# Merge and feed-forward stages of a hybrid encoder layer joined without a barrier, with the last row sum on POOL

### Which function is being tuned?

```python
# one layer; b, t = batch and rows; past keys/values may be empty
xn = rms_norm(x, g_pre_mix)
proj = xn @ w_in
q, k, v, u, g_rnn, g_a, g_b = jnp.split(proj, list(SPLITS), axis=-1)
...
o = stick_breaking_attention(q, k_all, v_all, past_len)
y_a = o.reshape(b, t, D_ATTN) @ w_a_out
uc, conv_new = causal_conv(u, conv_past, w_conv, b_conv)
hseq, h_last = rg_lru(uc, h_past, w_r, b_r, w_i, b_i, lam)
y_b = (hseq * jax.nn.gelu(g_rnn)) @ w_b_out
mix = (jax.nn.sigmoid(g_a) * y_a + jax.nn.sigmoid(g_b) * y_b) @ w_o
x = x + rms_norm(mix, g_post_mix)
hf = jnp.square(jax.nn.relu(rms_norm(x, g_pre_ffn) @ w_up))
x = x + rms_norm(hf @ w_down, g_post_ffn)
return x, k, v, conv_new, h_last
```

### What does the change do?

The barrier between merge and feed-forward is taken out. For this, the buffers of the feed-forward are laid over ones of the merge stage: `facc` becomes 17 pieces that lie in `mTh`, `wo`, the sigmoid buffers and the gate weights, and `hT`, `wu` and `wd` lie in `OT_all`, `QT_all` and `HG_all`, as before. The weights of the second group are loaded once the last branch product is done. The transposes of the last three row tiles move from the end of the merge loop to behind the first three sets of up products, and PE waits for single row tiles. In the last group DVE scales a finished row tile two tiles late instead of one, and the sum with the loaded row moves from DVE to POOL, where the 17 sums stand behind POOL's whole loop of squares.

```diff
@@ -768,10 +768,11 @@
         es2 = contextlib.ExitStack()
         OT_all = sb(eso, "OT_all", [128, 4, NTOK], BF16)
         xnH = sb(eso, "xnH", [128, 8, NTOK], BF16)
-        wga = [sb(eso, f"wga{i}", [128, 8, 128], BF16) for i in range(2)]
-        wgb = [sb(eso, f"wgb{i}", [128, 8, 128], BF16) for i in range(2)]
-        wa = [sb(eso, f"wa{i}", [128, 4, 128], BF16) for i in range(2)]
-        wbt = [sb(eso, f"wbt{i}", [128, 4, 128], BF16) for i in range(2)]
+        wgs = sb(eso, "wgs", [128, 6144], BF16)
...
@@ -1100,22 +1101,33 @@
 
         chunks = [(c0, min(512, NTOK - c0)) for c0 in range(0, NTOK, 512)]
         NC = len(chunks)
-        esg = contextlib.ExitStack()
-        xt = [sb(esg, f"xt{i}", [128, D]) for i in range(2)]
...
-        es6 = contextlib.ExitStack()
         mTh = sb(es6, "mTh", [128, 8, NTOK], BF16)
         wo = sb(es6, "wo", [128, 8, D], BF16)
-        sga = [sb(es6, f"sga{i}", [128, 512]) for i in range(2)]
-        sgb = [sb(es6, f"sgb{i}", [128, 512]) for i in range(2)]
+        sgs = sb(es6, "sgs", [128, 4, 512])
...
         xfb = [sb(es6, f"xfb{i}", [128, D], BF16) for i in range(4)]
         junk2 = sb(es6, "junk2", [128, D], BF16)
+        rl = [sb(es6, f"rl{i}", [128, 512]) for i in range(2)]
+
 
         qflat = QT_all[:, :, :].rearrange("p a n -> p (a n)")
-        wu0 = qflat[:, 0:4096].rearrange("p (k n) -> p k n", k=8)
-        wd0 = qflat[:, 4096:8192].rearrange("p (f n) -> p f n", f=4)
+        hflat = HG_all[:, :, :].rearrange("p a n -> p (a n)")
+        oflat = OT_all[:, :, :].rearrange("p a n -> p (a n)")
+        wu = [w[:, 0:4096].rearrange("p (k n) -> p k n", k=8) for w in (qflat, hflat)]
+        wd = [w[:, 4096:8192].rearrange("p (f n) -> p f n", f=4) for w in (qflat, hflat)]
+        hT = [oflat[:, i * 2048:(i + 1) * 2048].rearrange("p (f n) -> p f n", f=4) for i in range(2)]
+        mflat = mTh[:, :, :].rearrange("p a n -> p (a n)").bitcast(F32)
+        oflat32 = wo[:, :, :].rearrange("p a n -> p (a n)").bitcast(F32)
+        sflat = sgs[:, :, :].rearrange("p a n -> p (a n)")
+        gflat = wgs[:, :].bitcast(F32)
+        facc = ([mflat[:, i * D:(i + 1) * D] for i in range(8)] + [oflat32[:, i * D:(i + 1) * D] for i in range(4)]
+                + [sflat[:, i * D:(i + 1) * D] for i in range(2)] + [gflat[:, i * D:(i + 1) * D] for i in range(3)])
 
         d_wo = signal("d_wo")
...
@@ -1184,7 +1196,7 @@
                 if mt == 2:
                     G.dma_start(out=wo[:], in_=w_o.rearrange("(kc p) n -> p kc n", p=128)).then_inc(d_wo.h, d_wo.up(0, 16))
                 if mt == 3:
-                    load_ffn(0, wu0, wd0)
+                    load_ffn(0, wu[0], wd[0])
 
...
@@ -1219,26 +1231,27 @@
 
             for x in (len(gates) - 2, len(gates) - 1):
                 T.wait_ge(v_yz.h, v_yz.at(("z", *gates[x])))
-            for tl in range(NOWN + LAG):
+            for tl in range(NOWN):
                 if tl == NOWN - 1:
                     T.wait_ge(v_mt.h, v_mt.at(gates[-1]))
-                if tl < NOWN:
-                    if tl >= 3:
-                        T.wait_ge(v_mix.h, v_mix.at(tl - 3))
-                    for half in range(2):
-                        for kc in range(8):
-                            ins = T.matmul(pair[tl % 3][:, half * 512:(half + 1) * 512], lhsT=mTh[:, kc, tl * 128:(tl + 1) * 128],
-                                           rhs=wo[:, kc, half * 512:(half + 1) * 512], start=kc == 0, stop=kc == 7)
-                    ins.then_inc(p_mix.h, p_mix.up(tl))
+                if tl >= 3:
+                    T.wait_ge(v_mix.h, v_mix.at(tl - 3))
+                for half in range(2):
+                    for kc in range(8):
+                        ins = T.matmul(pair[tl % 3][:, half * 512:(half + 1) * 512], lhsT=mTh[:, kc, tl * 128:(tl + 1) * 128],
+                                       rhs=wo[:, kc, half * 512:(half + 1) * 512], start=kc == 0, stop=kc == 7)
+                ins.then_inc(p_mix.h, p_mix.up(tl))
                 if tl >= LAG:
-                    tr = tl - LAG
-                    T.wait_ge(v_xb.h, v_xb.at(("f", tr)))
-                    if tr >= 2:
-                        T.wait_ge(v_xnf.h, v_xnf.at(("f", tr - 2)))
-                    for kc in range(8):
-                        ins = T.transpose(out=pts[tr % 2][:, kc * 128:(kc + 1) * 128], in_=xfb[tr % 4][:, kc * 128:(kc + 1) * 128],
-                                          identity=ident[:])
-                    ins.then_inc(p_tr.h, p_tr.up(("f", tr)))
+                    pe_row_transposes(tl - LAG)
+
+        def pe_row_transposes(tr):
+            T.wait_ge(v_xb.h, v_xb.at(("f", tr)))
+            if tr >= 2:
+                T.wait_ge(v_xnf.h, v_xnf.at(("f", tr - 2)))
+            for kc in range(8):
+                ins = T.transpose(out=pts[tr % 2][:, kc * 128:(kc + 1) * 128], in_=xfb[tr % 4][:, kc * 128:(kc + 1) * 128],
+                                  identity=ident[:])
+            ins.then_inc(p_tr.h, p_tr.up(("f", tr)))
 
         LAG = 3
...
@@ -1302,37 +1315,16 @@
                     V.tensor_copy(out=xnH[:, :, tr * 128:(tr + 1) * 128],
                                   in_=pts[tr % 2][:, :].rearrange("p (k n) -> p k n", k=8)).then_inc(v_xnf.h, v_xnf.up(("f", tr)))
 
-        sync_merge()
-        pool_merge()
-        pe_merge()
...
-        rl = [sb(es7, f"rl{i}", [128, 512]) for i in range(2)]
-        hT = [oflat[:, i * 2048:(i + 1) * 2048].rearrange("p (f n) -> p f n", f=4) for i in range(2)]
-        xt = [sb(es7, f"xty{i}", [128, D]) for i in range(2)]
-        gpf = sb(es7, "gpf", [128, D])
-        d_gpf = signal("d_gpf")
-        yjunk = sb(es7, "yjunk", [128, D], BF16)
-        taken.clear()
 
         groups = [(fg, ci) for fg in range(8) for ci in range(NC)]
         NG = len(groups)
...
-            load_ffn(1, wu[1], wd[1])
             for g, (fg, ci) in enumerate(groups):
                 c0, n = chunks[ci]
+                if g == 0:
+                    G.wait_ge(p_yz.h, p_yz.at(("z", 7, NC - 1)))
+                    load_ffn(1, wu[1], wd[1])
                 if ci == 1 and 1 <= fg < 7:
                     G.wait_ge(p_dn.h, p_dn.at(("end", fg - 1)))
                     load_ffn(fg + 1, wu[(fg + 1) % 2], wd[(fg + 1) % 2])
@@ -1343,12 +1335,16 @@
                         G.wait_ge(p_dn.h, p_dn.at(("group", g - 2)))
                     G.tensor_tensor(out=hT[g % 2][:, f4, 0:n], in0=rl[u % 2][:, 0:n], in1=rl[u % 2][:, 0:n],
                                     op=ALU.mult).then_inc(g_h.h, g_h.up(u))
+            for tl in range(NOWN):
+                pool_rows(tl)
 
         def pe_up(g):
             fg, ci = groups[g]
             c0, n = chunks[ci]
             if ci == 0:
                 T.wait_ge(d_wf[fg % 2].h, d_wf[fg % 2].at(("d", fg)))
+            if fg == 0:
+                T.wait_ge(v_xnf.h, v_xnf.at(("f", (c0 + n) // 128 - 1)))
             for f4 in range(4):
                 u = 4 * g + f4
                 ps = take(("u", u), a_relu, u)
...
@@ -1374,9 +1370,15 @@
                 p_dn.found[p_dn.name, ("end", fg)] = p_dn.n
 
         def pe_ffn():
+
+            taken.clear()
+            taken.extend([[(v_mix, NOWN - 2)], [(v_mix, NOWN - 2)], [(v_mix, NOWN - 1)], [(v_mix, NOWN - 1)]])
+            T.wait_ge(v_mix.h, v_mix.at(NOWN - 3))
             for g in range(NG + 1):
                 if g < NG:
                     pe_up(g)
+                if g < LAG:
+                    pe_row_transposes(NOWN - LAG + g)
                 if g >= 1:
                     pe_down(g - 1)
 
...
@@ -1426,7 +1428,7 @@
                     if fg > 0:
                         for half in range(2):
                             key = (fg, tl, half)
-                            dst = facc[:, tl, half * 512:(half + 1) * 512]
+                            dst = facc[tl][:, half * 512:(half + 1) * 512]
                             V.wait_ge(p_dn.h, p_dn.at(key))
                             if fg == 1:
                                 V.wait_ge(a_acc.h, a_acc.at((0, tl, half)))
...
@@ -1434,25 +1436,26 @@
                                 V.wait_ge(v_acc.h, v_acc.at((fg - 1, tl, half)))
                             V.tensor_tensor(out=dst, in0=dst, in1=bank[place["d", *key]], op=ALU.add).then_inc(
                                 v_acc.h, v_acc.up(key))
-                    if fg == 7 and tl >= 1:
-                        dve_rows(tl - 1)
+                    if fg == 7 and tl >= 2:
+                        dve_rows(tl - 2)
+            dve_rows(NOWN - 2)
             dve_rows(NOWN - 1)
 
         def dve_rows(tl):
             V.wait_ge(a_rstd.h, a_rstd.at(("y", tl)))
-            if tl == 0:
-                V.wait_ge(d_gpf.h, d_gpf.at(0))
-            V.scalar_tensor_tensor(out=facc[:, tl, :], in0=facc[:, tl, :], scalar=stat[tl % 4][:, 2:3], in1=gpf[:],
+            V.scalar_tensor_tensor(out=facc[tl], in0=facc[tl], scalar=stat[tl % 4][:, 2:3], in1=gts[:, GPOSTF, :],
```

(60 more changed lines are left out.)

### Where does the old version spend its time?

One profiled execution on the slowest core, in us unless ns is written; L12 is line 12 of the kernel. 1 busy time (PEld: TensorE's weight loads), 2 busy tenths in 40 slices (PEclk: granted clock), 3 DMA queues, 4 the chain that ended last, 5 costly groups with the idle time before them and its releaser, 6 DMA issues.

```text
span 2669.1 us, 41675 instructions; the slowest of 8 cores (2657.5 to 2669.1 us)
## 1 busy us (share of the span) xinstructions
PE 2051.5 (77%) x11298; PEld 847.5 (32%) x11298; DVE 1885.4 (71%) x3100; ACT 1756.0 (66%) x2445; POOL 458.6 (17%) x432
## 2 busy tenths in 40 slices
PE   3788888887267677677776767766999699999993
PEld 1334444344122222122221212212444244444441
DVE  1499999998468888988889898896444703343456
ACT  2477877777478999999999999996223542111132
POOL 4143333433400000000000000000110023333321
PEclk8898999988678998999999999898999999999996
DMA  9423333221361111111111111121732522232126
GB/s 179 122 68 111 119 119 95 92 87 56 43 117 44 40 42 43 36 41 40 37 40 37 40 36 41 40 85 48 99 36 74 172 64 32 40 56 33 32 64 189
DMA packets 133761, 185.99 MB, mean 70 GB/s; under 512 B 56608, under 2 KB 91424, under 8 KB 131488
## 3 DMA queue, kind: packets, MB, share of 16 engines
q1 hardware_dynamic: 85936, 148.46, 18.7%
q0 software_dynamic: 47600, 34.87, 9.3%
HBM read 169.91 MB, written 48.26 MB: 82 GB/s over the span
## 4 chain that ended last, share of the span: by engine, by line
PE 38%; ACT 21%; DVE 16%; issue 16%; DMA 6%; POOL 1%; ACTq 1%; DVEq 1%; another core or an unknown queue 0%; SPq 0%; POOLq 0%
ACT sb_e L991 11%; PE big L1356 8%; PE big L1369 8%; PE big L1207 5%; DVE sb_uc L563 3%; PE big L352 3%; PE big L407 3%; ACT sb_lb L999 3%; DMA y_own<-sb_xty 3%; ACT sb_ab L1007 2%; PE big L920 2%; DVE sb_t L1022 2%; DMA sb_W<-w_in 2%; DVE sb_rr L659 1%; DVE sb_w L1037 1%
## 5 line engine op out<-in xcount | busy, mean ns | idle before, releaser
L991 ACT ACTIVATE sb_e<-big 128x1024 bf16<-128x1024 f32 (+3 forms) x650 | 618.0, 1102 | 80.3 <-PE big L925 72.3
L999 ACT ACTIVATE sb_lb<-sb_pp 128x1024 bf16<-128x1024 bf16 (+3 forms) x325 | 367.9, 1132 | 0.3 <-DVE sb_pp L1027 0.3
L1435 DVE TENSOR_TENSOR sb_facc<-sb_facc,big 128x512 f32<-128x512 f32 x238 | 162.0, 687 | 290.5 <-PE big L1369 290.2
L1007 ACT ACTIVATE sb_ab<-big 128x1024 bf16<-128x1024 f32 (+3 forms) x325 | 355.4, 1094 | 14.2 <-PE big L936 5.9
L920 PE MATMUL big<-sb_QT_all,sb_kv 64*128 64x512 bf16 (+3 forms) x1280 | 249.8, 383 | 126.7 <-ACT sb_e L991 80.3
L1393 ACT ACTIVATE sb_rl<-big 128x512 f32<-128x512 f32 (+1 forms) x160 | 85.0, 533 | 329.4 <-PE big L1356 320.1
L352 PE MATMUL big<-sb_xn,sb_W 128*128 128x512 bf16 (+1 forms) x1040 | 237.6, 386 | 19.6 <-DMA sb_W<-w_in 19.6
L975 PE MATMUL po<-sb_w,sb_kv 128*64 128x512 bf16 (+3 forms) x1280 | 188.9, 373 | 82.1 <-DVE sb_OT_all L1051 40.6
L936 PE MATMUL big<-sb_lb,sb_ntri 128*128 128x512 bf16 (+3 forms) x650 | 186.4, 371 | 83.0 <-ACT sb_lb L999 82.1
L1022 DVE TENSOR_TENSOR sb_t<-sb_fb,sb_e 128x1024 bf16<-128x1024 bf16 (+3 forms) x325 | 199.3, 613 | 37.1 <-DVE sb_e L1018 4.1
L948 PE MATMUL big<-sb_lb,sb_nutri 128*128 128x512 bf16 (+3 forms) x616 | 173.9, 367 | 66.5 <-ACT sb_ab L1007 66.3
(11 more groups left out here) (176 smaller groups left out, 3289.5 us busy)
## 6 DMA issues: line engine op xcount, KB each, us to landing
sb_kv<-KV_d SPq DMA_DIRECT2D x160, 256.0 KB, 2.7
sb_xT<-xT SPq DMA_DIRECT2D x16, 2048.0 KB, 9.7
KV_d<-sb_kvc SPq DMA_DIRECT2D x32, 512.0 KB, 6.0
X_d<-sb_x1s SPq DMA_DIRECT2D x17, 512.0 KB, 2.9
sb_xty<-X_d SPq DMA_DIRECT2D x17, 512.0 KB, 4.3
sb_xt<-xown SPq DMA_DIRECT2D x16, 512.0 KB, 4.4
y_own<-sb_xty SPq DMA_DIRECT2D x16, 512.0 KB, 5.1
sb_W<-w_in POOLq DMA_DIRECT2D x40, 128.0 KB, 23.1
```

The lines of the kernel that those rows point to most:

```text
L991: A.activation(out=dst[:, :, lo:512], in_=ZZ[:, g, :, lo:512], func=AF.Exp).then_inc(a_e.h, a_e.up((n, g)))
L999: A.activation(out=lb[n % 2][:, :, lo:512], in_=pp[n % 2][:, :, lo:512], func=AF.Ln, bias=1.0).then_inc(a_l.h, a_l.up(n))
L1007: A.activation(out=ab[n % 2][:, :, lo:512], in_=XX[:, :, lo:512], func=AF.Exp).then_inc(a_x.h, a_x.up(n))
```

### How fast was the old version?

| what | value |
|---|---|
| measured times | 2670.15, 2717.16, 2741.02 us, median 2717.16 us |
| profiled execution, own time | 2670.44 us |
| its span on the slowest core | 2669.1 us (cores 2657.5 to 2669.1 us) |
| mean granted TensorE clock, by core | 0.922 to 0.933 |
| PE busy | 2051.5 us, 77% |
| DVE busy | 1885.4 us, 71% |
| ACT busy | 1756.0 us, 66% |
| POOL busy | 458.6 us, 17% |
| chain that ended last, by engine | PE 38%, ACT 21%, DVE 16%, issue 16%, DMA 6% |

### What was expected?

It took PE to bound the 430 us after the entry and the string of output stores to bound the end: stores 17 us later plus 3 to 5 us for slower sums, about +20 us; 2730 us, range 2685 to 2765 us.

### What happened to the run time?

Slower: a run takes 0.79% more time than it did.

The changed kernel is slightly slower: the ratio of its runs to those of the kernel before is 1.0079, 95% interval 1.0043 to 1.0115. Its profiled execution took 2689.62 us, with a span of 2688.2 us on the slowest core, where before it was 2669.1 us. The plain medians, 2783.72 us (2688.31 to 2801.5) and 2717.16 us (2670.15 to 2741.02), come each from five executions of which three were over 1.5% longer than the fastest, in the changed kernel with the cores of one die or of both at a lower granted clock (0.86 to 0.90); the ratio leaves these out. The spans of the eight cores now are 2677.2 to 2688.2 us at clocks of 0.920 to 0.929, before 2657.5 to 2669.1 us at 0.922 to 0.933.

What follows compares the result with a forecast made beforehand.

Steps and rivals of the forecast that it cites:

- The barrier is worth about 16 us: Entry into the feed-forward: first up products fit around the last two row tiles, down products begin near 2143 us, about 16 us saved.
- the squares ready in time: Entry: the second set of up products follows at about 2135 us and the squares are ready by then.
- PE bounds what follows, so the gain is carried through: After the entry: PE bounds the next 430 us, so the saving of about 16 us is carried through.
- Its 2591 us for the changed kernel: Last group: the last up products end at 2607 us, or 2591 us with the entry's saving.
- The string of stores starts 17 us later: Kernel's end: POOL sums only behind its last square, so the first store falls at about 2594 us instead of 2577 us.
- The slower sum adds 0.2 to 0.4 us a step: Output stores: a sum takes 2 us on POOL against 1.24 us on DVE, adding 3 to 5 us in all.
- The sum of +20 us: Whole kernel: the terms together give about +20 us, a profiled span near 2690 us, not 2669 us.
- the forecast of a loss inside 2%: Whole kernel: slower, but by less than 2%; within 2% was given a chance of 0.9.
- The time set on the median of before: Whole kernel: a predicted time of 2730 us, range 2685 to 2765 us.
- The case held against it: Kernel's end: load, POOL sum and store fall into line at 8 us a row tile, median near 2785 us; over 2% slower 0.07.

### Why was the prediction right, and where its terms were off?

Three stretches are told apart here, each as the median of the eight cores: the entry (from the first product with `w_o` to the first down product), the middle (from there to the first output store) and the tail (to the end). The main cause of the outcome: the 17 last sums stand in POOL's program behind its last square, so the string of output stores starts 39.0 us later after the first down product than before (458.0 against 419.0 us, on every core), and the end hangs on that string. It eats the 11.7 us gained at the entry and the 5.4 us gained in the tail. With the sums still on POOL but taken as the tiles got ready, the first store came after 430.1 us and the median core ended at 2658.5 us instead of 2683.1 us; with the sums late on the faster DVE it ended at 2697.4 us.

- **The barrier is worth about 16 us.** The prediction took the first down product as the end of the entry and said that the first up products fit around the last two row tiles. Right in its mechanism; the median core gained 11.7 us (123.7 to 112.0 us). The missing part is a collision that the prediction did not see: without the barrier the weights of the second group are loaded while the merge loads its rows, and DVE waited for one row, 4.5 us on the slowest core and up to 6.1 us on the others. With that load put off (one execution) the entry was 107.6 to 108.0 us on all cores, a gain of 15.8 us. The prediction also had the squares ready in time; on the slowest core PE waited 0.9 us for the last one. The Trainium skill, page "DMA: Bandwidth & Descriptors", section "Issuing engines are not separate DMA queues", says that DMAs started by the scalar, sync or gpsimd engine run on the same 16 DMA engines and interleave; the 4.5 us for a row on SyncE's queue beside POOL's weight loads, gone once these were put off, agree. The barrier removed alone, with the sums on DVE, left 622.4 us of 632.0 us from the first `w_o` product to the end; the sums moved alone, with the barrier kept, made it 663.4 us, and both together 653.2 us.

- **PE bounds what follows, so the gain is carried through.** Right up to the last group: its up products came at 2551.58 us instead of 2564.05 us. PE's own work even ended 37 us earlier, since in the kernel before DVE waited for loaded rows and kept PSUM banks from PE. The prediction left this hold out: it reckoned the last up products of the kernel before to end at 2607 us, as if PE ran unhindered, and there they ended at 2624.2 us. Its 2591 us for the changed kernel fits (2594.8 us) because the change lifts the hold, which it didn't say. PE's waits in the kernel before, from 2571 us on (L1356 up product, L1369 down product, L1435 DVE's adding into `facc`):

```profile
PE big L1356 <- DVE sb_facc L1435: 8.8, 4, 4.5
PE big L1369 <- DVE sb_facc L1435: 7.6, 3, 3.4
```

  and in the changed kernel, from 2558 us on (L1365 down product, L1395 ACT's relu, L1437 DVE's adding):

```profile
PE big L1365 <- ACT sb_rl L1395: 0.9, 1, 0.9
PE big L1365 <- DVE sb_wo L1437: 0.6, 1, 0.6
```

  PE's last down products start at 2639.11 us before and run from 2598.22 to 2605.6 us after the change. Nothing came of it, because the end hangs on the stores and not on PE.

- **The string of stores starts 17 us later.** This was the deciding step, and its mechanism is what the runs showed: sums behind the last square, first store late. It was sized too small: the first store came 26 us later (2604.46 against 2578.41 us). The prediction let POOL's squares end at 2591 us with PE's last up products; they ended at 2601 us. Of these 10 us, 4 us are the entry's smaller gain, since the last up products ended at 2594.8 us. The other 6 us passed between PE's last up product and POOL's last square: ACT puts its norms of finished rows between the relus and made the last four at 2597.8 to 2600.5 us, and in between one square of 128 columns took POOL 1.44 us, where the ones behind it took 0.4 us, beside a scaling by DVE:

```profile
2598.29 1.44 POOL sb_OT_all L1336
```

```profile
2598.19 1.28 DVE L1446 SCALAR_TENSOR_TENSOR sb_wo<-sb_wo,sb_stat,sb_gts 128x1024 f32<-128x1024 f32 x1
```

  The first sum then took 3.45 us where 2 us were estimated; alone a sum took 2.34 us. The estimate rests on 0.94 us for a square of 512 columns, which is the mean over squares of 512 and of 128 columns; one of 512 columns took 1.04 us.

- **The slower sum adds 0.2 to 0.4 us a step.** This failed in its sign. The sum did get longer, 2.34 us on POOL against 1.23 us on DVE, but the string went from 5.6 to 5.2 us a tile, and the tail from 89.3 to 83.9 us. With the sum on DVE a store is issued 0.4 us behind a load and both run at once: the store takes about 5.1 us and the next load and store wait for it. With the sum on POOL the store is issued about 1.1 us behind the load and takes 3.4 to 4.1 us. That sums at the end of DVE's program bring the tail back to 89.9 us (one execution) shows that the difference comes with the engine of the sum; that it is the spacing of the transfers is read from the queue's timeline and was not tried by itself.

- **The sum of +20 us.** The spans differ by 19.1 us and the ratio is 1.0079; the forecast of a loss inside 2% held. That the sum came so near is luck in part, because two errors cancelled: the start of the string was put 9 us too early, and its length 11 us too long (4 us more than before, where it was 6.8 us less). The time set on the median of before, 2730 us with a range up to 2765 us, does not follow from the sum either: 2717.16 + 20 is 2737 us. It fell short of the plain median of 2783.72 us, on which the ratio does not rest. The case held against it, load, sum and store falling into line at 8 us a tile, adds up to about 2775 us by its own terms and not to 2785 us, and did not come: the pace was 5.2 us.

- **What the prediction did not ask** is why a row tile takes 5.6 us there at all. It took the pace from the trace as given. With five buffers instead of two a tile took 3.5 to 3.6 us and the tail 54.9 us, and the changed kernel then took 0.9976 of the time before (0.9951 to 1.0000, just short of clear) in spite of the late start.

### What carries over to other kernels?

When work moves to an engine with time to spare, look at where it lands in that engine's program order and not at how busy the engine is: POOL was 19% busy and yet began 35 us late, because its program put the last squares, and so their relus, first. Before a barrier is taken out, ask what its removal lets start early and which transfers that will meet; before an upstream gain is booked, ask which chain ends last, here a ring of load, sum and store over two buffers that gained nothing when PE ended 37 us earlier and that three more buffers shortened by a third.

### What was not expected of the hardware?

- DVE and POOL hold each other up when both run an elementwise instruction with SBUF inputs only, and the pattern is that of taking turns. In the changed kernel the first sums of 128x1024 took POOL up to 3.45 us, and 2.34 us once DVE was done:

```profile
L1452 POOL TENSOR_TENSOR sb_xt<-sb_xt,sb_mTh x8: 2337/2338/3450, 2601.0 to 2638.4; 128x1024 f32<-128x1024 f32 x8
```

  (duration in ns, least/median/most.) The first two of them, and DVE's scalings beside them:

```profile
2600.95 6.73 POOL L1452 TENSOR_TENSOR sb_xt<-sb_xt,sb_mTh 128x1024 f32<-128x1024 f32 x2
```

```profile
2600.89 1.28 DVE L1446 SCALAR_TENSOR_TENSOR sb_wo<-sb_wo,sb_stat,sb_gts 128x1024 f32<-128x1024 f32 x1
...
2603.28 2.19 DVE L1446 SCALAR_TENSOR_TENSOR sb_sgs<-sb_sgs,sb_stat,sb_gts 128x1024 f32<-128x1024 f32 x1
...
2606.59 2.17 DVE L1446 SCALAR_TENSOR_TENSOR sb_sgs<-sb_sgs,sb_stat,sb_gts 128x1024 f32<-128x1024 f32 x1
```

  The scaling that began just before the first sum kept its 1.28 us, and the sum grew by 1.1 us. The next scaling began during that sum, which ended at 2604.40 us, and ended 1.1 us behind it, 0.9 us longer than alone. So the one that begins second is the one that grows. DVE's two additions from 2602.08 us on, which take one input from PSUM, fell into the first sum as well and kept their 1.28 us for both. The turn-taking is read off these times and was not tried by itself. The Trainium skill, page "GPSIMD Engine Reference", section "Key points", says that the engine shares its SBUF interfaces with VectorE and that DVE instructions with two SBUF inputs contend; the trace agrees, with 1.1 us for POOL and 0.9 us for DVE.

- A longer step in a ring of transfers went with a faster ring: 5.2 us a tile with a sum of 2.34 us on POOL, 5.6 us with one of 1.23 us on DVE.

- The granted clock differed at the entry. The stretch from 2120 to 2144 us (busy us of PE, PEld, DVE, ACT and POOL, then the granted clock, DMA share, GB/s), before:

```profile
2120.00:2144.00 24.00, 7.89 (x57) 4.87 (x58) 16.23 (x17) 10.71 (x28) 0.37 (x1) 0.65 0.35 119
```

  and after the change:

```profile
2120.00:2144.00 24.00, 19.59 (x107) 9.16 (x106) 17.83 (x17) 12.89 (x33) 2.45 (x2) 1.00 0.50 169
```

  Before, PE was busy for 7.9 of the 24 us and the mean grant was 0.65; from 2128 to 2144 us, with PE busy for 3.2 of 16 us, it was 0.50, the lower level of 1.2 GHz. After, PE was busy for 19.6 us at 1.00, 2.4 GHz throughout. The first 64 up products before began in this stretch, at a grant of 0.56 from 2144 to 2148 us and 1.00 behind it, and took 15.78 us, where two full sets at the later pace are 2 x 6.91 = 13.8 us; these 2 us are part of what the entry gained.
